# Order and queue of the first loads in a hybrid decoder block on eight cores

### What does this kernel compute?

```python
h = rms_norm(x, norm_mix_g)
proj = h @ w_in                                   # 1024 -> 7 * 1024
gb, gc, xa, za, u, v, zb = split(proj)
a  = gb * causal_depthwise_conv3(gc * xa) * silu(za)
bo = chunked_spatial_gating(gelu(u), gelu(v), ...) * silu(zb)
x  = x + concat([a, bo]) @ w_out
x  = x + cross_attention(rms_norm(x), rms_norm(mem))
return rms_norm(x, norm_final_g)
```

### What does the change do?

No tile is issued on ScalarE's queue any more: each is issued on the sync queue where its normalisation is recorded, so the order there is x0, gains, x1, x2, x3, xh, x4 and so on. The call that issued five weight blocks at the start is gone. Block 0 is issued behind tile 0's two GpSimd instructions, and blocks 1 to 3 behind those of tiles 1 to 3. Block 4 is issued with blocks 5 and 6, by the existing call in the second token group.

```diff
         tcount = {"n": 0}
         preloaded = set()
-        for tt_ in (1, 3, 5, 7, 9, 11):
+        for tt_ in ():
             preloaded.add(tt_)
             P.dma("act", "xs%d" % (tt_ % NXS),
...
-        load_block_upto(5)
         P.act(lambda e: e.activation(out=sqj[:, 0, 0:1], in_=mhalf[:, 0:1], func=AF.Square), reads=["mhalf"], writes=[("sqj", 0)])
...
         grp = {0: [xfront(0)]}
         cdma("sp", gmixb, gmixb_d, "gmixb")
-        grp[0] += [xfront(tt) for tt in range(1, 4)]
+        load_block_upto(1)
+        for tt in range(1, 4):
+            grp[0].append(xfront(tt))
+            load_block_upto(1 + tt)
         for t_ in grp[0]:
             t_[0]()
         tcount["n"] = 16
```

### What did one profiled run look like?

How to read it: one execution, slowest core, us unless ns; L and a number is a source line. 1 busy time by engine, 2 the same in 40 slices (tenths; PEclk the granted TensorE clock), 3 DMA queues, 4 the chain that set the end, 5 groups by cost and what they waited for, 6 DMA issues and landing times.

```text
span 755.4 us, 14667 instructions; the slowest of 8 cores (752.3 to 755.4 us)
## 1 busy us (share of the span) xinstructions
PE 708.9 (94%) x5000; PEld 391.6 (52%) x5000; DVE 342.7 (45%) x718; ACT 283.1 (37%) x536; POOL 181.3 (24%) x339
## 2 busy tenths in 40 slices
PE   1689999999999999999999999889999999999994
PEld 0335445444444444444555554466666666666672
DVE  1577446063563550003666665434444444444443
ACT  2574223222222223335666665133222333233232
POOL 2464233011312413002545544200100010001000
PEclk9999999999999999999999999989999999999998
DMA  8941976304456757810231100441121211111201
GB/s 225 268 165 30 147 101 103 56 1 85 108 87 93 105 82 102 126 25 1 31 56 29 30 15 2 71 70 58 56 84 59 84 57 57 56 56 58 85 30 56
DMA packets 25448, 56.86 MB, mean 75 GB/s; under 512 B 2976, under 2 KB 7072, under 8 KB 25376
## 3 DMA queue, kind: packets, MB, share of 16 engines
q0 software_dynamic: 16880, 27.60, 24.9%
q1 hardware_dynamic: 7632, 25.20, 10.0%
q10 hardware_dynamic: 864, 3.15, 1.4%
HBM read 75.13 MB, written 8.39 MB: 111 GB/s over the span
## 4 chain that ended last, share of the span: by engine, by line
PE 89%; DVE 3%; DMA 3%; issue 2%; POOL 1%; ACT 1%; SPq 0%; POOLq 0%; DVEq 0%; ACTq 0%
PE ps L413 49%; PE ps L737 15%; PE ps L824 8%; PE ps L873 7%; DMA sb_mixT<-xh 3%; PE ps L846 2%; PE ps L836 2%; PE ps L466 1%; PE psT L438 1%; PE ps L864 1%; PE ps L557 1%; PE ps L566 1%; POOL sb_regB L349 1%; PE ps L814 1%; DVE sb_regB L359 1%
## 5 line engine op out<-in xcount | busy, mean ns | idle before, releaser
L413 PE MATMUL ps<-sb_regA,sb_regB 128*128 128x512 bf16 x1792 | 397.5, 379 | 2.3 <-ACT sb_regA L375 1.5
L413 PEld LDWEIGHTS ps<-sb_regA,sb_regB 128*128 128x128 bf16 x1792 | 171.7, 97 | 207.3 <-issue 7.4
L737 PE MATMUL ps<-sb_wout,sb_mixT 128*128 128x512 bf16 x512 | 115.2, 379 | 0.8 <-DVE sb_regB L469 0.8
L737 PEld LDWEIGHTS ps<-sb_wout,sb_mixT 128*128 128x128 bf16 x512 | 48.4, 98 | 54.6 <-issue 1.1
L526 POOL TENSOR_TENSOR sb_mixT<-sb_mixT,sb_regB 128x512 bf16<-128x512 bf16 x32 | 36.9, 1153 | 161.3 <-DVE sb_regB L524 150.8
L520 DVE SCALAR_TENSOR_TENSOR sb_regB<-sb_regB,sb_convw 128x512 bf16<-128x512 bf16 x64 | 63.8, 997 | 6.7
L460 ACT ACTIVATE sb_regB<-psT,sb_regB 128x128 bf16<-128x128 bf16 x128 | 48.2, 457 | 46.7 <-POOL sb_regB L455 46.7
L824 PE MATMUL ps<-sb_regB 128*128 128x128 bf16 x1024 | 62.2, 223 | 2.2 <-DVE sb_regB L817 2.2
L783 POOL TENSOR_SCALAR sb_regB<-sb_regB 128x1 f32<-128x1 f32 x32 | 6.1, 190 | 238.1 <-ACT sb_regB L806 126.1
L495 DVE TENSOR_TENSOR sb_regB<-ps,sb_regB 128x512 bf16<-128x512 f32 x32 | 22.1, 691 | 87.9 <-PE ps L413 87.9
L824 PEld LDWEIGHTS ps<-sb_regB 128*128 128x128 bf16 x1024 | 60.3, 100 | 2.5 <-issue 2.5
(11 more groups left out here) (90 smaller groups left out, 693.3 us busy)
## 6 DMA issues: line engine op xcount, KB each, us to landing
sb_regB<-w_in POOLq DMA_DIRECT2D x56, 256.0 KB, 6.6
sb_regB<-x SPq DMA_DIRECT2D x16, 512.0 KB, 3.8
out<-sb_regB SPq DMA_DIRECT2D x16, 512.0 KB, 2.8
sb_mixT<-x SPq DMA_DIRECT2D x10, 512.0 KB, 18.3
sb_wout<-w_kv POOLq DMA_DIRECT2D x4, 1024.0 KB, 17.1
sb_wout<-w_out POOLq DMA_DIRECT2D x4, 1024.0 KB, 13.9
sb_mixT<-x ACTq DMA_DIRECT2D x6, 512.0 KB, 18.1
sb_regB<-w_q POOLq DMA_DIRECT2D x2, 1024.0 KB, 17.5
```

Source lines behind the costliest of these rows:

```text
L413: P.pe(lambda e, k=k, b=b: e.matmul(out=psf[b][:, :], lhsT=wblk[:, slot, k, :], rhs=hT[:, k, 2 + tg * 512:2 + (tg + 1) * 512], start=(k == ...
L737: P.pe(lambda e, cg=cg, jc=jc: e.matmul(out=psf[B[cg]][:, :], lhsT=mixT[:, jc, r0:r0 + 128], rhs=wout[:, jc, cg * 512:(cg + 1) * 512], sta ...
```

### How long did it take before?

| what | value |
|---|---|
| time, median of 3 runs | 756.1 us (755.81 to 756.3) |
| profiled execution: span of the slowest core | 755.4 us (cores 752.3 to 755.4) |
| TensorE busy over the span | 708.9 us, 94% |
| TensorE busy from 0 to 25 us | 4.04 us |
| TensorE busy from 25 to 35 us | 6.97 us |
| TensorE busy from 35 to 62 us | 22.89 us |
| TensorE busy from 62 to 100 us | 37.58 us |
| weight block, issue to landing, median of all 56 | 6.6 us |

### What happened to the run time?

Faster: a run takes 0.51% less time than it did.

The changed kernel takes 0.9949 of the time of the kernel before (95% interval 0.9934 to 0.9964): 752.3 us, the median of 751.55, 752.28 and 753.29, against 756.0 us. By the ratio that is 3.9 us less (2.7 to 5.0 by the interval), 0.5%. Three other runs of the changed kernel, slowed by a lower clock on one or both dies, are left out. The profiled execution took 752.28 us, and the span of its slowest core, core 7, is 750.7 us.

A forecast was written before the change was run, and what follows sets the result against it. The prediction took transfer bandwidth up to the halo rows xh to bound the start: the first main matmul moves from 27.9 to 21.7 us, 6.2 us less, and later stages shift whole, giving 750.0 us, range 747.0 to 753.5.

The forecast's parts named there:

- Bandwidth bounds the start, and xh gates the first main matmul: First 50 us: transfers share 210 to 300 GB/s; the chain of waits spends 19.56 us on the halo rows xh.
- xh lands near 17 us instead of 22: Start: with tiles, gains and xh in order on the sync queue, xh's transfer ends near 17 us, not 22.
- 313 GB/s for the sync queue: Sync queue's own cost, from 7.89 MB in 42.0% of 60 us; prices the 3.1 MB up to xh.
- 1.8 us of the transfer engines for a weight block: Start: price of each weight block moved in between ahead of xh, from 9 us for five.
- 10 us of tiles: Sync queue, from about 3 us on: x0, gains, x1, x2, x3 and xh, 3.1 MB, take 10 us.
- two or three blocks: Start: two or three weight blocks are transferred in between before xh lands, at 1.8 us each.
- The halo's 5.8 us from square to matmul stay: Halo at the start: xh's square to first main matmul still takes 5.8 us; that matmul starts at 21 to 22.
- The sum, 27.9 - 21.7 = 6.2: Whole kernel: first main matmul moves from 27.9 to 21.7 us, giving the full gain of 6.2 us.
- The last tile's square can move up as much before its transfer binds: x15's square, at 48.44 us, can move up by about as much as the first main matmul before its transfer binds.
- Later stages shift whole: After the start: later stages are TensorE-bound, so they move earlier by the whole gain.
- the way to slower: Blocks issued from about 8 us need 24.4 us, the first coming at 32; about 760 us; slower given 0.06.
- by 20 us: Start: weight blocks expected landed by 20 us, with one rival queue instead of two and four blocks spread out.

### Why was the prediction right in its direction and too large?

The prediction was 750.0 us, 6.2 us less than before, in a range of 747.0 to 753.5. Measured was a ratio of 0.9949, 752.3 us, 3.9 us less. The direction, the range and the mechanism were right; the gain was taken 1.6 times too large.

The main cause of the measured outcome: the halo tile xh, which TensorE's queue needs before the first main matmul, lands 4.0 us earlier (its square starts at 17.13 instead of 21.16 us, mean of the eight cores), because less is transferred ahead of it. That brings the first main matmul 4.0 us earlier, and the time 3.9 us down. Until xh's square the transfer engines spent 14.6 us of work instead of 19.8 (slowest cores). It takes both halves of the change. With the queue order alone the kernel took 0.9996 of the time before, with the spaced weight blocks alone 0.9986, with both 0.9949; the first main matmul came a mean of 0.4, 1.3 and 4.0 us earlier. With the order alone, the five blocks issued at once moved 1.13 MB ahead of xh's square instead of 0.58 and took up the time that the tiles had left.

Point by point, each step of the prediction in short:

- Bandwidth bounds the start, and xh gates the first main matmul: right. The first main matmul follows xh's square by 5.79 us on average in four kernels, before, with either half and with both, and 4.03 us of earlier xh are 4.03 us of earlier matmul.
- xh lands near 17 us instead of 22: right; its square started at 17.39 on the slowest core. The prices behind it, 313 GB/s for the sync queue and 1.8 us of the transfer engines for a weight block, were right as well: with the whole change 12.2 us moved 3.83 MB of tiles, and with the queue order alone 7.9 us moved 1.13 MB of blocks, 1.8 us for 256 KB. (The 256 KB are what a block writes; it reads 512 KB, like a tile, and a tile takes about as long: 12.2 us for 3.83 MB is 1.7 us for 512 KB.) The amounts were off both ways, and that the sum held is in part luck: 10 us of tiles were counted ahead of xh and 12.2 were spent, as 0.7 MB of tiles behind xh went along; two or three blocks were counted, 3.6 to 5.4 us, and 2.4 us were spent.
- The halo's 5.8 us from square to matmul stay, so the first main matmul starts at 21 to 22: this is the step that failed. 17 and 5.8 are 22.8, and 22.92 was measured (mean of the cores). The sum, 27.9 - 21.7 = 6.2, did not follow from its own terms.
- The other end of that difference was also taken too high. 27.86 us is the start on the profiled core, the latest of the eight; their mean was 26.95. With both mended, 26.95 - 22.8 is 4.15 us, close to the 3.9 measured. (The profiled cores by themselves give 27.86 - 23.18 = 4.68.)
- The last tile's square can move up as much before its transfer binds: right, it moved up by 4.66 us on the slowest cores, with no wait before it.
- Later stages shift whole: right. TensorE was busy 593.2 us of the 600 from 100 to 700 us in both kernels.
- The blocks, issued late, may hold up the first matmul till 32 us (the way to slower): it did not happen. The four blocks of the start landed 8.8 to 11.5 us after their issues, where the five issued at once had taken 16.0 to 29.1 us, and the matmul did not wait for them. The prediction expected them by 20 us, and there it was wrong, though nothing hung on it: the first was there at 19 us at the latest, the other three landed between 21 and 28 us.

What the prediction did not see is how near the next gates are. With the halo computed from tile 0, so that nothing waited for xh, the first main matmul gained only 0.9 us, as GpSimd's chain of factors and block issues takes 2.14 us a tile; and the second token group gained 0.2 us, as the square of tile 7, which waits for its transfer, came no earlier. With xh's 512 KB left out as well, the second group started 1.5 us earlier than with the change, and the time ratio was 0.9917 (0.9896 to 0.9938). So the bytes up to tile 7 are the next bound; no other order of the transfers was tried.

### What carries over to other kernels?

Where the start of a kernel is bound by transfers, count the transfer engines' time that is spent before the first tile that gates the work, queue by queue, and not only the queue that carries it. Taking a queue away can give its share to the other queues with work waiting: here GpSimd's queue went from 18.0% to 36.4% of the transfer engines' time up to xh's square. The tiles' new order gained nothing while five weight blocks were issued at once in a queue of their own, and it paid once those were issued one by one. And take the start from all cores, since the profiled one need not stand for them: before the change it was the latest of the eight, 27.86 us against a mean of 26.95.

### What did the runs show of the hardware?

- A weight block that is cast to bf16 on its way, and counted in the profile with the 256 KB that it writes, cost the transfer engines 1.8 us, about as much as a plain tile of 512 KB (1.7 us). It reads 512 KB too: the profile's MB of a casting queue understate what it takes from the others.
- The two halves of the change were worth 0.3 and 1.1 us alone and 3.9 us together. The five blocks, issued at once at the start, had moved 0.58 MB by 22.07 us next to two queues of tiles (the kernel before), and 1.13 MB by 21.82 us next to one (the order alone).
- A small GpSimd instruction right behind a block issue took 0.79 to 0.80 us, and 0.18 us elsewhere in the same stretch. What it waits for in there was not tried.
